# Encoder layer on eight cores: two gain rows and a block of x load later, the u blocks get buffers of their own

## The chip, the cores and the metric

One Trainium2 chip (trn2), eight cores, one launch. Each core computes the output rows of its own 128 tokens and nothing is exchanged between cores. The metric is the device time of the slowest core in microseconds. The engines of a core are TensorE (PE), VectorE (DVE), ScalarE (ACT) and GpSimd (POOL); SyncE (SP) issues most of the loads, POOL some of them. Each engine, and SP's queue of loads, works in program order and waits on semaphores.

## The reference

One layer, 1024 tokens of width 1024, fp32. Cut to its shape:

```python
def swiglu(x, w1, w2):                 # w1: 1024 x 5632, w2: 2816 x 1024
    z = x @ w1
    return (silu(z[..., :2816]) * z[..., 2816:]) @ w2

h += 0.5 * rms_norm(swiglu(rms_norm(h, ffn1_norm_pre), ffn1_w1, ffn1_w2), ffn1_norm_post)
u = rms_norm(h, mix_norm_pre)
z = u @ w_in                           # attention q, k, v | mLSTM q, k, v, output gate, gates | two branch gates
a = windowed_gqa(...) @ w_branch_attn  # 8 heads, window of 128 to each side
m = mlstm_bidirectional(...) @ w_branch_mlstm   # forward and backward scans, summed
h += rms_norm((sigmoid(g_a) * a + sigmoid(g_m) * m) @ w_out, mix_norm_post)
h += 0.5 * rms_norm(swiglu(rms_norm(h, ffn2_norm_pre), ffn2_w1, ffn2_w2), ffn2_norm_post)
h += rms_norm((p @ w_ple_proj) * sigmoid(rms_norm(h, ple_norm_pre) @ w_ple_gate), ple_norm_post)
```

## The kernel before

Every fp32 product is made of three matmuls in a reduced format: an operand is split into a high part (ScalarE, a copy with rounding) and a low part (VectorE or POOL, operand minus high part), and TensorE adds high x high, high x low and low x high.

**Stages.** The first FFN runs over all 1024 tokens on every core, since the mixer needs u of all of them: 22 hidden units in a Strassen-like scheme of seven products each (`product_pe`), then the down projection, again seven products (`DOWN_ORDER`: P1, P7, P6, P5, P4, P3, P2) of 11 steps each, 77 steps of 12 matmuls (`down_step`). A P7 step loads two w2 quarters and one hidden block, the others one and one, into twelve `down_raw` buffers. Late down steps carry the post and pre norms of finished token blocks: `post_norm(0)`, behind step 59, is the first to read `gain_a`, and `pre_norm(0)`, behind step 62, the first to read `gain_b`. The normalised u goes to SBUF (turned) and to DRAM (`u_dram`, spilled by POOL).

Then come the projections of the mixer, the mLSTM's weights and denominators (`weights_pe`, `scores_pe`), the attention (`att_pe`), the values, the branch products, the output projection, the second FFN and the last gate, all of them for the core's own 128 tokens or with few columns.

**The stream of blocks.** From the mixer on all weights come as 151 blocks of up to 512 KB in one order (`stream`, numbered b). The names of the first block of each part: `B_AQ` 0, `B_KV` 4, `B_MQ` 6, `B_MG` 10, `B_MK` 11, `B_SIG` 15 (24 gate blocks: the output gate of the mLSTM and the two branch gates), `B_UT` 39 (8 blocks of u from `u_dram`), `B_WV` 47 (8 blocks of V weights), `B_WA` 55, `B_WM` 59, `B_WO` 67, `B_PP` 75, `B_F2` 77 (66 blocks of the second FFN), `B_PG` 143. For each block SP loads it into a raw slot (`load`), ScalarE makes `w_hi` (`split_hi`, L454), VectorE or POOL makes `w_lo` (`split_lo`, L458; `split_lo_pool`, L463), and TensorE multiplies (`own_product`, L472 to L474). `w_hi` and `w_lo` have four places, so the split of block b waits until block b - 4 is consumed. The order of consumption is that of the numbers.

**Raw slots.** Blocks below `B_UT` use five slots in turn, blocks from `B_UT` on thirteen (five and eight more), blocks from `B_WM` + 4 on fifteen. A load waits until the last block in its slot is split. The first users of the eight more slots wait for the inverse denominators and for the attention's output (`r_done`, `osb_ready`), because those slots lie in its buffers.

**The order of SP's queue** is written out by hand in the sync block: the loads of the first FFN (`ffn1_sp`), then blocks 1, 2, ... in order. Ahead of block 5 (`b == RAW`, the block `B_KV` + 1) stands `stage(sp, NB - 1)`, the load of the last block of x for the residual, which waits for down step 76.

**POOL** stores the hidden sums of the first FFN (`hidden_pool`), issues the broadcast loads of `gain_a` and `gain_b` right behind the last of them, and then waits for step 76 (`mix_norm_pool`). Later it takes every second low part of the gate blocks. At the end of the attention it issues five more broadcast rows for the later norms.

**Between the gates.** In `att_pe` a step of attention on TensorE holds the scores of one head, two gate blocks (8 + 2 x step and the next), the turn of the probabilities of an earlier head and their product with V. ScalarE (`att_act`) does, in this order for each j: the copy of the turned probabilities (`keep`, L1906), the exponentials, the high parts of two blocks (up to block `B_SIG` + 13 + 2j).

Of the kernel before, what the change touches and what calls it, by code (L numbers as in the profile page):

```python
# [25 lines left out]
P = 128  # L26
# [3 lines left out]
NB = S // P  # L30
# [4 lines left out]
UNITS = FFN // P  # L35
# [53 lines left out]
B_SIG = B_MK + MH  # L89
N_SIG = 6  # L90
B_UT = B_SIG + 4 * N_SIG
B_WV = B_UT + KD
B_WA = B_WV + KD
B_WM = B_WA + 4
# [5 lines left out]
B_END = B_PG + KD  # L100
# [6 lines left out]
POOL_LO_MERGE = ()  # L107
POOL_LO = POOL_LO_NORM + POOL_LO_SIG + POOL_LO_MERGE
RAW, RAW_MORE, RAW_LAST = 5, 8, 2
B_MORE, B_LAST = B_UT, B_WM + 4  # L110

# [40 lines left out]
ITEMS_ALL = UNIT_ITEMS + 2 * STEPS  # L154
# [32 lines left out]
def build(nc, t, out):  # L187
    with ExitStack() as ctx:
        base = (nc.sbuf_base + 63) // 64 * 64

        def at(name, kb, shape, dt=F32):
            return nc.alloc_sbuf_tensor_at(name, shape, dt, offset=base + int(kb * KB))

        def sem(name):
# [35 lines left out]
        w_hi = at("w_hi", 152, [P, SPLIT, 1024], F32R)  # L230
        w_lo = at("w_lo", 168, [P, SPLIT, 1024], F32R)
        w_raw = [at(f"w_raw{n}", kb, [P, 1024]) for n, kb in enumerate((184, 192, 196, 200, 188))] + \
                [at(f"w_raw{RAW + n}", kb, [P, 1024]) for n, kb in enumerate((108, 112, 116, 120, 124, 132, 140, 144, 60, 64))]

        ident = at("ident", 204, [P, P])
        ident_r = at("ident_r", 204.5, [P, P], F32R)
# [146 lines left out]

        def raw_slot(b):

            if b < B_MORE:
                return b % RAW
            if b < B_LAST:
                return (b - B_MORE) % (RAW + RAW_MORE)
            n = (b - B_LAST) % (RAW + RAW_MORE + RAW_LAST)  # L390
            return RAW + RAW_MORE + n if n < RAW_LAST else (B_LAST - B_MORE + n - RAW_LAST) % (RAW + RAW_MORE)
# [19 lines left out]
        def step_done(step):  # L411
            return f1_done, UNIT_ITEMS + step + 1

        def load(sp, b, before=()):
            users = raw_users(b)
            for wait in before:
                sp.wait_ge(*wait)
            if users:

                sp.wait_ge(*split_done(users[-1]))  # L420
            elif b == 0:

                sp.wait_ge(*left_done(UNITS - 1, "P2"))
            elif b < RAW:

                sp.wait_ge(*down_split(FREED[b - 1]) if b - 1 < len(FREED) else (f1_lo, ITEMS_ALL))
            src = stream[b]
            nk, n = src.shape[1], src.shape[2]
            sp.dma_start(w_raw[raw_slot(b)][:, 0:nk * n].rearrange("p (k n) -> p k n", k=nk), src
                         ).then_inc(raw_loaded[raw_slot(b)], 16)  # L430

        def split_done(b):

# [3 lines left out]

        def raw_in(b):
            slot = raw_slot(b)
            before = 0  # L440
            if slot >= RAW + RAW_MORE:
                before = 1
            elif slot:
                before = len(DOWN_LOADS[slot - RAW if slot >= RAW else NB + slot % 4::DOWN_RAW]) + (slot >= RAW)
            return raw_loaded[slot], 16 * (before + len(raw_users(b)) + 1)
# [46 lines left out]
        def sems(text):  # L492
            return [sem(x) for x in text.split()]
# [12 lines left out]
        quarter_in = [sem(f"quarter_in{n}") for n in range(4)]  # L506
# [7 lines left out]
         qpad_done, qconv_step, qfeat_ready) = sems(  # L514
            "q_left kv_left zq_left rot_made q_roped k_roped q_turned k_turned qst_zero qst_ready attk_ready "
            "qpad_done qconv_step qfeat_ready")
        bias_zero, gate_zeroed, row_act, row_dve, key_left, pad_done, conv_step, keys_ready = sems(
            "bias_zero gate_zeroed row_act row_dve key_left pad_done conv_step keys_ready")
        arg_done, exp_done, s_done, a_made, den_done, den_dve, r_hi, r_done, p_made, p_sum, phi_ready, plo_ready = sems(
# [729 lines left out]
        def staged_in(i):  # L1249
# [5 lines left out]
        TURN_BEHIND = (67, 68, 71, 72)  # L1255
        STAGE_BEFORE = (36, 38, 40, 42, 70, 72, 74)
        STREAM_BEFORE = 66
        MIX_ACT = {58: (("first", 0),), 59: (("first", 1),), 61: (("second", 0),), 62: (("second", 1),), 63: (("first", 2),),
                   64: (("first", 3),), 67: (("second", 2),), 68: (("second", 3),), 71: (("keep", 0),), 72: (("keep", 1),),
                   74: (("split", 0),), 75: (("keep", 2),), 76: (("keep", 3), ("split", 1))}  # L1260
# [1295 lines left out]
        def row(name, cols=slice(None)):  # L2556
            return t[name][0:1, cols].to_broadcast([P, D])

        @block.gpsimd
        def _(pool):  # L2560
            nc.gpsimd.memset(ident[:, :], 0.0).then_inc(ident_zero, 1)
            pool.wait_ge(ident_zero, 1)
            nc.gpsimd.affine_select(out=ident[:, :], in_=ident[:, :], compare_op=ALU.not_equal, fill=1.0, base=0,
                                    pattern=[[-1, P]], channel_multiplier=1).then_inc(ident_ready, 1)
            nc.gpsimd.memset(eps[:, 0:1], EPS).then_inc(eps_ready, 1)
            nc.gpsimd.memset(eps[:, 1:2], 4.0 * EPS).then_inc(eps_ready, 1)
            nc.gpsimd.memset(ones[:, :], 1.0).then_inc(eps_ready, 1)
            nc.gpsimd.memset(gate_bias[:, :], 0.0).then_inc(bias_zero, 1)

            start_pool(pool)  # L2570
            pool.dma_start(sinks[:, :], t["attn_sink"].to_broadcast([P, AH])).then_inc(small_in, 16)
            pool.wait_ge(bias_zero, 1)
            by_head = t["b_gates"].rearrange("a (w g h) -> w (a h) g", w=2, g=2)
            for way in range(2):
                pool.dma_start(gate_bias[32 * way:32 * way + MH, :], by_head[way], allow_slow_non_contiguous=True
                               ).then_inc(small_in, 16)
            pool.dma_start(pads[:, :, :, :].rearrange("p b s n -> p (b s n)"), table("pads")).then_inc(small_in, 16)
            pool.dma_start(rope[:, :, :, :].rearrange("p b s n -> p (b s n)"), table("rope")).then_inc(small_in, 16)
            for g in range(GROUPS):
                hidden_pool(pool, g)  # L2580
            pool.dma_start(gain_a[:, :], row("ffn1_norm_post")).then_inc(gains_in, 16)
            pool.dma_start(gain_b[:, :], row("mix_norm_pre")).then_inc(gains_in, 16)
            mix_norm_pool(pool)

            pool.wait_ge(u_made, NB)
            pool.dma_start(sel_in[:, :, :].rearrange("p b n -> p (b n)"), table("sel")).then_inc(tables_in, 16)
            pool.dma_start(heads_in[:, :, :].rearrange("p b n -> p (b n)"), table("heads")).then_inc(tables_in, 16)
            pool.dma_start(order_in[:, :, :].rearrange("p b n -> p (b n)"), table("order")).then_inc(tables_in, 16)
            pool.wait_ge(spilled, 16 * NB)
            pool.dma_start(den_sel[:, :, :].rearrange("p b n -> p (b n)"), table("den")).then_inc(tables_in, 16)  # L2590
            convolve_queries(pool)
            own_columns(pool)
            for b in POOL_LO_SIG[:3]:
                split_lo_pool(pool, b)

            pool.wait_ge(*consumed(B_MK + MH - 1))
            pool.dma_start(window[:, :], table("window")).then_inc(window_in, 16)
            pool.wait_ge(row_dve, ROW_STEPS + 2)
            for b in POOL_LO_SIG[3:5]:
                split_lo_pool(pool, b)  # L2600
            pool.wait_ge(arg_done, VB)
            pool.dma_start(mlstm_gain[:, :], row("mlstm_norm")).then_inc(mgain_in, 16)
            for b in POOL_LO_SIG[5:]:
                split_lo_pool(pool, b)
            pool.wait_ge(mgain_in, 16)
            pool.wait_ge(sig_done, 1)
            gated = sig[:, 0:2, :].rearrange("p n m -> p (n m)")
            nc.gpsimd.tensor_tensor(gated, gated, mlstm_gain[:, :], ALU.mult).then_inc(gs_ready, 1)
            pool.wait_ge(gs_ready, 1)
            pool.dma_start(p_in[:, :], t["p"][:, :]).then_inc(p_loaded, 16)  # L2610

            pool.wait_ge(ot_done, 1)
            for n, name in enumerate(("mix_norm_post", "ffn2_norm_pre", "ffn2_norm_post", "ple_norm_pre",
                                      "ple_norm_post")):
                pool.dma_start(gains[n][:, :], row(name)).then_inc(own_gains, 16)

            pool.wait_ge(own_gains, 16 * 5)
            own_gains_pool(pool)
            for b in POOL_LO_MERGE:
                split_lo_pool(pool, b)  # L2620

        @block.sync
        def _(sp):
# [13 lines left out]
            for b in range(5, NB):  # L2637
                load_x(b)
            ffn1_sp(sp)
            for b in range(1, B_END):  # L2640
                if b == RAW:
                    stage(sp, NB - 1)
                if b == B_UT:
                    load(sp, b, [(spilled, 16 * NB)])
                elif b >= B_LAST and not raw_users(b):

                    load(sp, b, [consumed(B_UT + KD - 1)])
                elif b >= B_MORE and not raw_users(b):

                    load(sp, b, [(r_done, VB), (osb_ready, 1)])  # L2650
                else:
                    load(sp, b)
# [345 lines left out]
```

## Time and profile before

| | us |
|---|---|
| median of 3 runs | 1062.76 |
| the fastest of them | 1061.19 |
| the profiled execution | 1067.59 |
| span of its slowest core (core 3) | 1065.7 |
| span of its fastest core (core 2) | 1054.7 |
| PE busy on core 3 | 1030.5 |
| DVE busy | 794.1 |
| ACT busy | 547.6 |
| POOL busy | 189.4 |

One of the three runs was disturbed and took longer (1191.99 us). The span is the time from the first to the last instruction of a core; the profiled execution took 1.9 us more than its longest span. The page is of core 3. PEclk is the granted clock of TensorE as a share of its full 2.4 GHz; 0.5 is its other level, 1.2 GHz. DMA share is the mean busy share of the core's 16 DMA engines, and GB/s what they moved.

### The profile page before, as it was taken

How to read it: one execution, taken by the hardware profiler on the slowest of the kernel's cores; microseconds unless marked ns; L12 is line 12 of the kernel's file. 1: busy time of each engine (PE TensorE's matmuls, PEld its weight loads, DVE VectorE, ACT ScalarE, POOL GpSimd, SP SyncE). 2: the span in 40 equal slices, each digit the busy share in tenths (PEclk: the TensorE clock that was granted, in tenths of full speed). 3: DMA queues.
4: the chain of work that ended last, by engine and by line, in shares of the span. 5: the costliest groups of instructions: out<-in, count | busy, mean ns of one | idle time of the engine just before them, and what ended most of it. 6: DMA issues, size and time to landing. Idle time of an engine off the chain costs nothing.

```text
span 1065.7 us, 13588 instructions; the slowest of 8 cores (1054.7 to 1065.7 us)
## 1 busy us (share of the span) xinstructions
PE 1030.5 (97%) x4813; PEld 850.9 (80%) x4813; DVE 794.1 (75%) x1067; ACT 547.6 (51%) x849; POOL 189.4 (18%) x164
## 2 busy tenths in 40 slices
PE   7999999999999999999999999999899999999987
PEld 5788888888888888887888888898677889778775
DVE  6857666766766766675878797877977837999887
ACT  7533333333333333344434476655365746688676
POOL 2602202221220220220000000036244323000000
PEclk9999999999999999999999999999999999999999
DMA  7024333423424333499887675694154399999992
GB/s 218 22 81 118 105 84 109 129 79 106 122 74 115 119 107 82 153 243 274 259 264 217 191 216 160 187 250 146 47 163 153 120 251 306 310 312 316 316 326 97
DMA packets 128036, 185.10 MB, mean 174 GB/s; under 512 B 8827, under 2 KB 65201, under 8 KB 127970
## 3 DMA queue, kind: packets, MB, share of 16 engines
q1 hardware_dynamic: 119522, 153.98, 49.0%
q0 software_dynamic: 8448, 30.27, 8.8%
q8 instruction: 38, 0.62, 0.3%
q14 instruction: 28, 0.23, 0.1%
HBM read 159.31 MB, written 24.90 MB: 173 GB/s over the span
## 4 chain that ended last, share of the span: by engine, by line
PE 80%; DVE 10%; DMA 5%; ACT 3%; issue 1%; SPq 0%; DVEq 0%; ACTq 0%
PE acc L472 25%; PE acc L474 25%; PE acc L473 25%; DVE w_lo L458 3%; DMA w_raw<-ffn_w 3%; DVE keys L1616 2%; DMA down_raw<-ffn_w 2%; ACT w_hi L454 1%; PE acc L791 1%; PE acc L1778 1%; PE acc L1772 1%; PE acc L2314 1%; DMA w_raw<-w_in 1%; PE acc L1372 1%; PE acc L1876 0%
## 5 line engine op out<-in xcount | busy, mean ns | idle before, releaser
L458 DVE TENSOR_TENSOR w_lo<-w_raw,w_hi 128x1024 fp32r<-128x1024 f32 x135 | 172.3, 1299 | 42.7 <-ACT w_hi L454 41.0
L454 ACT ACTIVATE w_hi<-w_raw 128x1024 fp32r<-128x1024 f32 x150 | 156.4, 1057 | 68.2 <-PE acc L474 43.8
L472 PE MATMUL acc<-S_hi,item_hi 128*128 128x512 f32 x336 | 130.7, 389 | 0.0
L473 PE MATMUL acc<-S_lo,item_hi 128*128 128x512 f32 x336 | 130.7, 389 | 0.0
L474 PE MATMUL acc<-S_hi,item_lo 128*128 128x512 f32 x336 | 130.7, 389 | 0.0
L472 PE MATMUL acc<-item_hi 128*128 128x512 f32 x308 | 121.0, 393 | 2.4 <-DVE item_lo L910 2.4
L473 PE MATMUL acc<-item_lo,item_hi 128*128 128x512 f32 x308 | 120.6, 391 | 0.0
L474 PE MATMUL acc<-item_hi,item_lo 128*128 128x512 f32 x308 | 120.4, 391 | 0.0
L910 DVE TENSOR_TENSOR item_lo<-item_f,item_hi 128x512 fp32r<-128x512 f32 x85 | 73.0, 859 | 60.9 <-ACT item_hi L895 60.9
L472 PE MATMUL acc<-A_hi,item_hi 128*128 128x512 f32 x284 | 112.9, 398 | 0.7 <-DVE A_lo L709 0.7
L474 PE MATMUL acc<-A_hi,item_lo 128*128 128x512 f32 x284 | 111.9, 394 | 0.0
L473 PE MATMUL acc<-A_lo,item_hi 128*128 128x512 f32 x284 | 111.8, 394 | 0.0
L895 ACT ACTIVATE item_hi<-down_raw 128x512 fp32r<-128x512 f32 x110 | 67.0, 626 | 69.9 <-PE acc L474 60.7
L910 DVE TENSOR_TENSOR item_lo<-down_raw,item_hi 128x512 fp32r<-128x512 f32 x110 | 78.1, 729 | 25.4 <-ACT item_hi L895 25.0
L910 DVE TENSOR_TENSOR item_lo<-quarter,item_hi 128x512 fp32r<-128x512 f32 x67 | 62.2, 929 | 25.6 <-ACT item_hi L895 25.6
L472 PEld LDWEIGHTS acc<-S_hi,item_hi 128*128 128x128 f32 x336 | 63.1, 188 | 13.2
L474 PEld LDWEIGHTS acc<-S_hi,item_lo 128*128 128x128 f32 x336 | 63.1, 188 | 13.1
L473 PEld LDWEIGHTS acc<-S_lo,item_hi 128*128 128x128 f32 x336 | 63.1, 188 | 13.0
L472 PEld LDWEIGHTS acc<-item_hi 128*128 128x128 f32 x308 | 58.1, 189 | 14.8 <-DVE item_lo L910 2.8
L895 ACT ACTIVATE item_hi<-quarter 128x512 fp32r<-128x512 f32 x67 | 42.2, 630 | 51.6 <-PE acc L474 51.6
L474 PEld LDWEIGHTS acc<-item_hi,item_lo 128*128 128x128 f32 x308 | 58.2, 189 | 12.3
L473 PEld LDWEIGHTS acc<-item_lo,item_hi 128*128 128x128 f32 x308 | 58.2, 189 | 12.0
(366 smaller groups left out, 2114.5 us busy)
## 6 DMA issues: line engine op xcount, KB each, us to landing
w_raw<-ffn_w SPq DMA_DIRECT2D x66, 512.0 KB, 14.5
w_raw<-w_in SPq DMA_DIRECT2D x46, 512.0 KB, 5.9
quarter<-ffn_w SPq DMA_DIRECT2D x88, 256.0 KB, 4.1
down_raw<-ffn_w SPq DMA_DIRECT2D x88, 256.0 KB, 5.6
down_raw<-hid_dram SPq DMA_DIRECT2D x77, 256.0 KB, 4.7
hid_dram<-hid_sum POOLq DMA_DIRECT2D x11, 1024.0 KB, 6.0
hid_dram<-hid_f POOLq DMA_DIRECT2D x11, 512.0 KB, 3.2
x_in<-x SPq DMA_DIRECT2D x8, 512.0 KB, 10.2
```

The costliest lines, as they stand in the source:

```text
L454: nc.scalar.activation(w_hi[:, b % SPLIT, :], w_raw[raw_slot(b)][:, :], ACT.Copy).then_inc(whi_ready, 1)
L458: nc.vector.tensor_tensor(w_lo[:, b % SPLIT, :], w_raw[raw_slot(b)][:, :], w_hi[:, b % SPLIT, :].bitcast(F32), ALU.subtract).then_inc(wlo_ ...
L472: nc.tensor.matmul(acc, a_hi, b_hi, start=first, stop=False, skip_group_check=more)
L473: nc.tensor.matmul(acc, a_hi, b_lo, start=False, stop=False, skip_group_check=more)
L474: return nc.tensor.matmul(acc, a_lo, b_hi, start=False, stop=last, skip_group_check=more)
L791: mm = nc.tensor.transpose(turn_place(i)[:, k * P:(k + 1) * P], turn_source(x, b)[:, k * P:(k + 1) * P], ident[:, :])
L895: nc.scalar.activation(item_hi[:, m % SLOTS, :], item_source(m), ACT.Copy).then_inc(f1_hi, FIRST_SLOT + 1 if m == FIRST_SLOT else 1)
L910: nc.vector.tensor_tensor(item_lo[:, m % SLOTS, :], item_source(m), item_hi[:, m % SLOTS, :].bitcast(F32), ALU.subtract).then_inc(f1_lo, F ...
L1372: mm = nc.tensor.transpose(turned_place(i)[:, k * P:(k + 1) * P], u_tok[:, ORDER[i], k * P:(k + 1) * P], ident[:, :])
L1616: nc.vector.scalar_tensor_tensor(out=keys[:, h, :, cols], in0=src, scalar=tap(k, MH + h), in1=keys[:, h, :, cols], op0=ALU.mult, op1=ALU.a ...
L1772: mm = nc.tensor.matmul(bank(VB + b)[:, h * P:(h + 1) * P], keys[:, h, b, :], q_feat[:, h, :], start=True, stop=True)
L1778: mm = nc.tensor.matmul(DEN, den_sel[:, v, MH - 1 - h:MH - 1 - h + ROWS], weighed[:, v, h * P:(h + 1) * P], start=(v == 0 and h == 0), sto ...
```

## The change

1. POOL waits for down step 44 (`ROWS_BEHIND`) before it issues the broadcast loads of `gain_a` and `gain_b`.
2. SP takes the loads in the order of the list `LOADS` and no longer in the order of the numbers. Up to block `B_SIG` + 12 it is the same. Then gate blocks 13 to 23 alternate with other blocks: u block 0 follows gate block 13, u block 1 gate block 14, and so on to u block 7 behind gate block 20; behind gate blocks 21, 22 and 23 come V blocks 5, 6 and 7. The rest follows in order. The order of consumption is unchanged.
3. The last block of x (`stage(sp, NB - 1)`) stands ahead of block 7 instead of block 5.
4. The eight u blocks have eight raw slots of their own (`w_raw` gets eight more places, at 0 to 28 KB). Each is used once. Their arrival is counted on semaphores of earlier stages that are free by then (`once_in`). The wide ring of slots starts at `B_WV` (`B_MORE`), and the places of its eight more slots are put in another order.
5. Waits: a u block's load waits for the spills of u and for `den_done` (the denominators' last product), because the new places lie in the keys and rows that this product and the steps before it read. V blocks 5 to 7 wait for `den_dve` 5.

```diff
@@ -107,7 +107,14 @@
 POOL_LO_MERGE = ()
 POOL_LO = POOL_LO_NORM + POOL_LO_SIG + POOL_LO_MERGE
 RAW, RAW_MORE, RAW_LAST = 5, 8, 2
-B_MORE, B_LAST = B_UT, B_WM + 4
+B_MORE, B_LAST = B_WV, B_WM + 4
+
+ONCE = B_WV - B_UT
+
+LOADS = list(range(1, B_SIG + 13))
+for _n in range(11):
+    LOADS += [B_SIG + 13 + _n, B_UT + _n if _n < ONCE else B_WV + RAW + _n - ONCE]
+LOADS += [b for b in range(B_WV, B_END) if b not in LOADS]
 
 
 
@@ -230,7 +237,8 @@
         w_hi = at("w_hi", 152, [P, SPLIT, 1024], F32R)
         w_lo = at("w_lo", 168, [P, SPLIT, 1024], F32R)
         w_raw = [at(f"w_raw{n}", kb, [P, 1024]) for n, kb in enumerate((184, 192, 196, 200, 188))] + \
-                [at(f"w_raw{RAW + n}", kb, [P, 1024]) for n, kb in enumerate((108, 112, 116, 120, 124, 132, 140, 144, 60, 64))]
+                [at(f"w_raw{RAW + n}", kb, [P, 1024]) for n, kb in enumerate((140, 144, 132, 124, 116, 120, 112, 108, 60, 64,
+                                                                                                  0, 4, 16, 20, 8, 12, 24, 28))]
 
         ident = at("ident", 204, [P, P])
         ident_r = at("ident_r", 204.5, [P, P], F32R)
@@ -383,8 +391,10 @@
 
         def raw_slot(b):
 
+            if b < B_UT:
+                return b % RAW
             if b < B_MORE:
-                return b % RAW
+                return RAW + RAW_MORE + RAW_LAST + b - B_UT
             if b < B_LAST:
                 return (b - B_MORE) % (RAW + RAW_MORE)
             n = (b - B_LAST) % (RAW + RAW_MORE + RAW_LAST)
@@ -427,7 +437,7 @@
             src = stream[b]
             nk, n = src.shape[1], src.shape[2]
             sp.dma_start(w_raw[raw_slot(b)][:, 0:nk * n].rearrange("p (k n) -> p k n", k=nk), src
-                         ).then_inc(raw_loaded[raw_slot(b)], 16)
+                         ).then_inc(raw_in(b)[0], 16)
 
         def split_done(b):
 
@@ -437,6 +447,9 @@
 
         def raw_in(b):
             slot = raw_slot(b)
+            if B_UT <= b < B_WV:
+                signal, counted = once_in[b - B_UT]
+                return signal, counted + 16
             before = 0
             if slot >= RAW + RAW_MORE:
                 before = 1
@@ -514,6 +527,9 @@
          qpad_done, qconv_step, qfeat_ready) = sems(
             "q_left kv_left zq_left rot_made q_roped k_roped q_turned k_turned qst_zero qst_ready attk_ready "
             "qpad_done qconv_step qfeat_ready")
+
+        once_in = ((quarter_in[0], 16 * (UNITS + 1)),) + tuple((x, 16 * (UNITS + 2)) for x in quarter_in[1:]) + (
+            (silu_done, 2 * UNITS), (prod_done, 2 * UNITS), (f1_lo, ITEMS_ALL), (f1_hi, ITEMS_ALL))
         bias_zero, gate_zeroed, row_act, row_dve, key_left, pad_done, conv_step, keys_ready = sems(
             "bias_zero gate_zeroed row_act row_dve key_left pad_done conv_step keys_ready")
         arg_done, exp_done, s_done, a_made, den_done, den_dve, r_hi, r_done, p_made, p_sum, phi_ready, plo_ready = sems(
@@ -1255,6 +1271,8 @@
         TURN_BEHIND = (67, 68, 71, 72)
         STAGE_BEFORE = (36, 38, 40, 42, 70, 72, 74)
         STREAM_BEFORE = 66
+
+        ROWS_BEHIND = 44
         MIX_ACT = {58: (("first", 0),), 59: (("first", 1),), 61: (("second", 0),), 62: (("second", 1),), 63: (("first", 2),),
                    64: (("first", 3),), 67: (("second", 2),), 68: (("second", 3),), 71: (("keep", 0),), 72: (("keep", 1),),
                    74: (("split", 0),), 75: (("keep", 2),), 76: (("keep", 3), ("split", 1))}
@@ -2578,6 +2596,7 @@
             pool.dma_start(rope[:, :, :, :].rearrange("p b s n -> p (b s n)"), table("rope")).then_inc(small_in, 16)
             for g in range(GROUPS):
                 hidden_pool(pool, g)
+            pool.wait_ge(*step_done(ROWS_BEHIND))
             pool.dma_start(gain_a[:, :], row("ffn1_norm_post")).then_inc(gains_in, 16)
             pool.dma_start(gain_b[:, :], row("mix_norm_pre")).then_inc(gains_in, 16)
             mix_norm_pool(pool)
@@ -2637,11 +2656,13 @@
             for b in range(5, NB):
                 load_x(b)
             ffn1_sp(sp)
-            for b in range(1, B_END):
-                if b == RAW:
+            for b in LOADS:
+                if b == RAW + 2:
                     stage(sp, NB - 1)
-                if b == B_UT:
-                    load(sp, b, [(spilled, 16 * NB)])
+                if B_UT <= b < B_WV:
+                    load(sp, b, [(spilled, 16 * NB), (den_done, 1)])
+                elif B_WV + RAW <= b < B_WV + RAW + 3:
+                    load(sp, b, [(den_dve, 5)])
                 elif b >= B_LAST and not raw_users(b):
 
                     load(sp, b, [consumed(B_UT + KD - 1)])
```

## Rows read from the trace of the kernel before

**Rows 1.** Spans of the cores and their mean granted clock (cores view).
```profile
core 3: 1065.7 us, clock 0.988
...
core 7: 1055.7 us, clock 0.995
```

**Rows 2.** Stretches, core 3: us, busy PE PEld DVE ACT POOL, PEclk, DMA share, GB/s.
```profile
480.00:500.00 20.00, 17.62 (x71) 14.06 (x70) 11.51 (x18) 8.78 (x14) 0.00 (x0) 0.91 1.00 258
660.00:700.00 40.00, 38.23 (x234) 34.65 (x233) 33.69 (x37) 26.80 (x49) 5.05 (x8) 0.96 0.71 198
915.00:1000.00 85.00, 82.45 (x381) 66.41 (x380) 77.59 (x81) 65.92 (x75) 0.00 (x0) 1.00 1.00 312
1000.00:1047.00 47.00, 42.14 (x213) 33.81 (x211) 38.65 (x41) 34.23 (x41) 0.00 (x0) 0.96 0.96 314
```

**Rows 3.** Chain of work that ended last: start us, us, what.
```profile
471.92 16.90 DMA down_raw<-ffn_w
...
675.78 7.27 DMA w_raw<-w_in
...
1019.62 10.04 DMA w_raw<-ffn_w
...
1032.00 0.61 DVE ht_lo L2447
```

**Rows 4.** DMA issues: names, queue, count, size, median us to landing.
```profile
gain_b<-mix_norm_pre POOLq DMA_DIRECT2D x1, 512.0 KB, 18.6
```

**Rows 5.** Three shorter stretches, core 3, the same columns.
```profile
480.00:485.00 5.00, 5.00 (x24) 4.13 (x23) 1.99 (x3) 1.02 (x2) 0.00 (x0) 1.00 0.99 161
580.00:590.00 10.00, 10.00 (x46) 8.28 (x45) 9.11 (x13) 3.35 (x6) 0.00 (x0) 1.00 0.45 142
846.00:852.00 6.00, 6.00 (x35) 5.09 (x34) 4.04 (x9) 3.64 (x5) 0.00 (x0) 1.00 0.01 3
```

**Rows 6.** Waits of PE, core 3, 805 to 1060 us: total us, times, longest.
```profile
PE acc L472 <- DVE w_lo L458: 3.7, 8, 0.7
PE acc L472 <- DVE ht_lo L2447: 1.8, 1, 1.8
...
PE acc L1869 <- ACT prob_t L1906: 0.8, 1, 0.8
```

**Rows 7.** Waits of ACT, core 3, 975 to 1040 us.
```profile
ACT w_hi L454 <- DMA w_raw<-ffn_w: 14.9, 25, 1.4
```

**Rows 8.** Timeline of PE, core 3: first matmuls of down steps 0 and 1.
```profile
457.79 0.39 PE L472 MATMUL acc<-item_hi 128*128 128x512 f32 x1
...
460.51 0.39 PE L472 MATMUL acc<-item_hi 128*128 128x512 f32 x1
```

**Rows 9.** Line L429, the block loads, issued from 950 to 990 us.
```profile
DMA to landing us min/median/max: 13.3/15.2/19.4
```

**Rows 10.** Line L429, the block loads, issued from 786 to 846 us.
```profile
DMA to landing us min/median/max: 3.7/4.8/6.3
```

**Rows 11.** Timeline of PE, core 3: denominators' last product; a head's probabilities times V.
```profile
803.74 1.96 PE L1778 MATMUL acc<-weighed,den_sel 128*64 128x128 f32 x16
...
835.75 0.78 PE L1876 MATMUL acc<-att_v,prob_t 128*128 128x64 f32 x6
```

**Rows 12.** Timeline of ACT, core 3: split of gate block 23, next probability copy.
```profile
831.12 1.06 ACT L454 ACTIVATE w_hi<-w_raw 128x1024 fp32r<-128x1024 f32 x1 [0.39 <-DMA w_raw<-w_in]
...
832.61 0.46 ACT L1906 COPY prob_t<-acc 128x384 f32<-128x384 f32 x1
```

**Rows 13.** DMA view, core 3, 806 to 850 us: GB/s in 40 slices.
```profile
GB/s 0 7 0 0 0 0 0 35 298 143 45 331 404 365 412 346 222 257 17 2 58 305 112 0 43 210 352 335 197 367 411 402 73 0 0 0 0 15 0 0
```

**Rows 14.** Waits of PE, core 7, 805 to 1060 us.
```profile
PE acc L472 <- DVE w_lo L458: 2.3, 6, 0.6
PE acc L1821 <- DVE weighed L1826: 1.4, 1, 1.4
PE acc L472 <- DVE ht_lo L2447: 1.4, 2, 0.7
```

## The prediction, made before the changed kernel was run

> **What bounds the kernel now.** I read the spans of the cores first, then the busy time by stretch, then the chain of work that ended last, and for each place it names the waits and the timeline. The cores end at two levels: some near core 3's 1065.7 us, the others near core 7's 1055.7 us [rows 1]. The time of a run is that of the slowest core, so the first question is what the slow kind waits for and the fast kind does not. TensorE is busy almost all the time, even in the poor stretch from 915 to 1000 us for 82.45 of 85 us, so only its idle time and the time it spends at the lower clock can be won [rows 2].
>
> Four places stand out on core 3, the slowest.
>
> (a) From 480 to 500 us, where the second product of the first FFN's down projection starts, TensorE is busy for 17.62 of 20 us at a clock of 0.91: 2.4 us idle, and 0.09 x 20 = 1.8 us lost to the lower level of 1.2 GHz that follows [rows 2]. The chain shows why: a quarter of w2 was issued at 471.92 and landed 16.90 us later [rows 3]. In the same microseconds POOL's two broadcast rows are in flight, 512 KB each, the later one landing after 18.6 us [rows 4]. While they run, the DMA engines are fully busy and yet move only 161 GB/s [rows 5]. Sum 4.2 us.
>
> (b) From 660 to 700 us TensorE is idle for 1.8 us, and the clock is 0.96, 1.6 us more [rows 2]. The chain passes there through a block of w_in issued at 675.78 that took 7.27 us [rows 3]: it is B_KV+1, which stands in SyncE's queue behind the block of x that waits for the last down product. Sum 3.4 us.
>
> (c) In the attention, among the branch gates, TensorE waits 0.8 us for a copy of the probabilities; ScalarE's splits of the first blocks of u stand ahead of that copy [rows 6].
>
> (d) In the second FFN ScalarE waits 25 times for loads, 14.9 us in all, from 975 us on [rows 7]. From 805 us on TensorE waits 3.7 us for w_lo, of which I leave 0.9 us to waits that come before 955 us, and 1.8 us for ht_lo [rows 6]. The ht_lo wait comes of a load too: the chain goes from one issued at 1019.62 with 10.04 us straight to it [rows 3]. The clock over 1000 to 1047 us is 0.96, 1.9 us [rows 2]. Sum 2.8 + 1.8 + 1.9 = 6.5 us. The DMA engines are full in this part, at 312 GB/s, while from 846 to 852 us they moved 3 GB/s [rows 2, 5].
>
> **The change part by part.**
>
> *The two rows wait for step 44.* They leave the stretch of (a). At the 161 GB/s seen there their 1.05 MB held the DMA engines for 6.5 us, at 312 GB/s it would be 3.4 us. So the quarter lands 3.4 to 6.5 us earlier, and 2.4 us is enough: gain 4.2 us. A down step is 460.51 - 457.79 = 2.72 us [rows 8], so step 44 ends at 457.8 + 45 x 2.72 + 4.2 = 584 us, where the DMA engines are busy to 0.45 and move 142 GB/s [rows 5]. The first reader of gain_a stands behind step 59, 41 us later, against a landing of 18.6 us. Behind the new wait POOL has these two loads and then work that waits for step 76 anyway. Cost nothing; with this cover gone it would be the 4.2 us again at another place.
>
> *The block of x goes behind two more blocks.* B_KV+1 and the first block of the mLSTM queries no longer stand behind the wait for step 76. Their slots are freed by the splits of the first two blocks, which lie before it, so they leave some 3 to 6 us earlier, and TensorE was late by 1.8 us only. Gain 3.4 us on core 3. The block of x itself leaves when step 76 is done, as before: nothing.
>
> *The u blocks and three blocks of V go between the gate blocks.* This has two effects, of opposite sign.
>
> The gain is in the tail. The hole at 846 us is filled: 11 blocks, 5.8 MB, 18 us at 312 GB/s, are in SBUF before the later norms' gains and the other V blocks compete. A load takes a median of 15.2 us in the second FFN and 4.8 us between the gates [rows 9, 10]. The difference, 10 us, is the queue, and the head start lets it drain before the second FFN starts. There a block takes 1.68 us at 312 GB/s, and TensorE needs half a down step for it, 1.36 us: it loses 0.32 us a block, over the some 35 blocks from 975 to 1034 us 11 us. The 10 us cover nearly all. Gain 6.5 us on core 3, and 0.8 us for (c). The ring of slots limits how far the loads run ahead, so I keep back 1 us.
>
> The cost is at 806 to 843 us. The first u load waits for den_done, which the last product of the denominators sets at 803.74 + 1.96 = 805.7 us [rows 11]. SyncE's queue is in order, so gate block 14 and all behind it, which were loaded from 794 us on, now stand behind that wait. From there u and gate blocks alternate, and gate block 23, the last, is twentieth in line. One load alone takes 3.7 us [rows 10], so it lands at 809.4 + 19 s, with s the time of one block. ScalarE splits it ahead of the probability copy that TensorE needs next: the split started at 831.12, the copy ended at 832.61 + 0.46 = 833.07, TensorE took it up at 835.75 [rows 11, 12]. About 2.5 us were free, so TensorE's delay is 809.4 + 19 s - 833.6 = 19 s - 24.2. Bounds for s: the busiest slices of this stretch move 412 GB/s, 1.27 us, no delay [rows 13]; the full tail 312 GB/s, 1.68 us, delay 7.7 us [rows 2]. Both kinds of core will run this stretch at once, with full queues, which is nearer to the second row; I take 1.55 us, delay 5.3 us. It comes in about four pieces of 1.3 us. Core 7 has a single wait of 1.4 us [rows 14], short of the 1.8 us that cost clock in (b); pieces that long would cost 1.7 us each, at the upper bound three of them, 5 us.
>
> The Trainium skill, HBM Reference, section Access, says that the two cores of a pair share one memory domain and get about 358 GB/s each when both stream. By that figure s would be an estimated 1.46 us and the delay 3.6 us. The trace gives 312 GB/s in its full tail, below the page.
>
> The added waits for the spills and for den_dve cost nothing: the spills are waited for on VectorE before the key convolutions, long before, and the queue reaches the three V blocks after sixteen more loads.
>
> **Sum.** Core 3: 1065.7 - 4.2 - 3.4 - 6.5 - 0.8 = 1050.8. Core 7 lacks (a) and (b) and has 2.3 - 0.9 = 1.4 us on w_lo, 1.4 us on ht_lo and 1.4 us in (c): 1055.7 - 4.2 = 1051.5 [rows 1, 14]. So both kinds meet near 1051.5. With 5.3 for the gates and 1 kept back the span is 1057.8. The profiled execution took 1067.6 us for its span of 1065.7, 1.9 more: 1059.7, 7.9 us less than before. The median of the runs, 1062.8, lies 4.8 us below that execution. If that offset stays the result is 1054.9; if it came of larger stalls on the slow cores it is 1059.7. I take 1057.
>
> **Rivals.**
>
> *The gate loads hide (15%).* s is 1.27 us and there is no delay. For it: slices of 412 GB/s. Against: the partner core's queue was not full then. Time 1057 - 5.3 = 1051.7.
>
> *The head start is lost (15%).* The five later gain rows, which still leave when the attention ends, hold the DMA engines as the two rows did in (a), or the ring holds the loads back, and (d) stays. For it: 161 GB/s while two such rows ran. Against: 11 blocks less stand in the queue beside them. Time 1057 + 5.5 = 1062.5, no change.
>
> *Slower (10%).* The alternation makes the loads the bound between the gates, with three pieces that cost clock. It decides where 1051.5 + 1 + 19 s - 24.2 + 5 reaches 1065.7, at s = 1.71 us; at 2.0 us (262 GB/s) the span is 1071, a time of 1068 to 1073. For it: 258 GB/s over 480 to 500 us [rows 2]. Against: there broadcast rows were in the mix, here none are.
>
> *The rows do not free (a) (5%).* The product that starts there takes three quarters a step and fills the DMA engines by itself. The wait stays, on slow cores alone: 1057 + 3 = 1060.
>
> **How the numbers follow.** The forecast (both kinds of core alike, 1054 to 1060) has 55%. The range goes from a little below the first rival to a little above the second: 1050 to 1064. A measurement here tells about 2%, 21 us, from no change. No sum above gains that much: faster 0.03. The slower rival gets there only at s near 2.8 us: 0.03. Within 2%: 0.94.
>
> **What would show it.** Right: the cores' spans within 4 us of each other; TensorE busy throughout 480 to 500 and 660 to 700 us; ScalarE's waits for loads in the second FFN mostly gone and landings there well under 15 us at its start; TensorE waiting some 5 us in all between 815 and 845 us, for prob_t or w_lo. Wrong: landings of 15 us all through the second FFN and the wait for ht_lo still there; no waits between the gates, or over 9 us of them.

## The result, and the profile after

| | kernel before | changed kernel |
|---|---|---|
| time, median of the runs made side by side | 1063.25 us | 1070.06 us |
| span of the slowest core, profiled execution | 1065.7 us (core 3) | 1067.5 us (core 7) |
| spans of all cores | 1054.7 to 1065.7 us | 1060.8 to 1067.5 us |

The ratio is 1.0061, with an interval of 1.0045 to 1.0077: some 7 us slower, where some 6 us faster had been forecast. That is within 2%, and above the range. The kernel before is itself not the same on every chip (medians of 1062.5 to 1068.0 us), so each ratio below is against runs on the same chip. Four of the kernels below ran first on a chip that granted the clock at 0.90 to 0.94 throughout, where the kernel before took 1118.0 us; the readings below rest on their later runs at the full clock.

First the spans of the changed kernel (cores view), to be held against [rows 1].

```profile
core 3: 1063.2 us, clock 0.989
...
core 7: 1067.5 us, clock 0.987
```

Core 3, of the slow kind before, gained 2.5 us, and core 7, of the fast kind, lost 11.8. The two levels came closer, 6.7 us apart where they were 11.0 and where the forecast wanted 4, but they did so near the upper one. The stretches of core 3 that answer to [rows 2]:

```profile
480.00:500.00 20.00, 20.00 (x90) 16.57 (x89) 14.05 (x23) 10.77 (x18) 0.00 (x0) 1.00 0.94 278
660.00:700.00 40.00, 39.84 (x270) 36.76 (x270) 37.55 (x42) 28.38 (x58) 8.38 (x14) 1.00 0.78 234
...
1000.00:1047.00 47.00, 45.78 (x244) 39.04 (x243) 43.01 (x46) 36.92 (x44) 0.00 (x0) 1.00 0.92 298
```

TensorE is busy for 20.00 of 20 us where it had 17.62, for 39.84 of 40 where it had 38.23, and the granted clock is 1.00 in all three, where it had been 0.91 and 0.96. The wins (a), (b) and (d) are there. The landings of the block loads issued from 950 to 990 us on core 3, against [rows 9]:

```profile
DMA to landing us min/median/max: 5.4/8.1/12.8
```

So the time went elsewhere. The waits of TensorE on core 7 from 805 us on, against [rows 14]:

```profile
PE acc L1887 <- ACT prob_t L1924: 7.4, 3, 3.9
PE acc L485 <- POOL w_lo L476: 1.3, 1, 1.3
```

They all lie between the branch gates, as the timeline of TensorE on core 7 from 816 to 840 us shows (in brackets the idle time ahead of an instruction, and what ended it):

```profile
817.09 0.49 PE L485 MATMUL acc<-w_hi,own_hi 128*128 128x512 f32 x1 [1.34 <-POOL w_lo L476]
822.62 0.88 PE L1887 MATMUL acc<-ident,prob 128*128 128x128 f32 x3 [3.88 <-ACT prob_t L1924]
830.17 0.53 PE L1887 MATMUL acc<-ident,prob 128*128 128x128 f32 x3 [0.25 <-ACT prob_t L1924]
838.22 0.87 PE L1887 MATMUL acc<-ident,prob 128*128 128x128 f32 x3 [3.24 <-ACT prob_t L1924]
```

Together 8.7 us. The probability copy is late because ScalarE, which works in order, waits ahead of it for a gate block (timeline of ScalarE, core 7; the splits at 820.57 and 835.65 us stand ahead of the two long waits):

```profile
820.57 1.06 ACT L467 ACTIVATE w_hi<-w_raw 128x1024 fp32r<-128x1024 f32 x1 [3.37 <-DMA w_raw<-w_in]
822.01 0.47 ACT L1924 COPY prob_t<-acc 128x384 f32<-128x384 f32 x1
...
835.65 1.06 ACT L467 ACTIVATE w_hi<-w_raw 128x1024 fp32r<-128x1024 f32 x1 [3.01 <-DMA w_raw<-w_in]
...
841.29 1.06 ACT L467 ACTIVATE w_hi<-w_raw 128x1024 fp32r<-128x1024 f32 x1 [1.54 <-DMA w_raw<-w_in]
```

The last of these splits, at 841.29 us, is that of gate block 23, twentieth in the queue from the first u load on; no wait of TensorE comes behind this one. The first u load is issued at 801.25 us:

```profile
801.25 0.37 SPq L439 DMA_DIRECT2D w_raw<-u_dram  x1
```

The chain of waits that ended last now passes through two of these loads, where [rows 3] had one of w2, one of w_in and one of the second FFN:

```profile
802.68 10.82 DMA w_raw<-w_in
...
818.84 16.79 DMA w_raw<-w_in
```

And the same microseconds by stretch on core 7, with granted clock, DMA share and GB/s as the last three columns:

```profile
806.00:812.00 6.00, 6.00 (x26) 4.66 (x25) 4.46 (x9) 4.07 (x7) 2.49 (x1) 1.00 0.95 282
812.00:818.00 6.00, 4.66 (x22) 3.36 (x21) 2.26 (x7) 2.72 (x4) 2.37 (x1) 1.00 0.98 301
818.00:824.00 6.00, 2.12 (x11) 1.67 (x10) 2.49 (x7) 2.52 (x5) 2.30 (x1) 0.75 0.97 277
824.00:830.00 6.00, 5.92 (x19) 4.22 (x18) 2.13 (x3) 2.98 (x5) 0.83 (x2) 0.68 1.04 355
830.00:836.00 6.00, 4.81 (x24) 3.70 (x24) 4.61 (x7) 2.05 (x5) 1.58 (x1) 1.00 0.97 285
836.00:842.00 6.00, 3.78 (x13) 3.10 (x14) 4.22 (x7) 4.45 (x8) 2.35 (x1) 0.67 0.93 334
842.00:850.00 8.00, 8.00 (x35) 6.51 (x34) 6.88 (x10) 6.60 (x13) 4.77 (x2) 0.82 0.77 255
```

Two things are to be seen. The DMA engines are full from 806 to 842 us, share 0.93 to 1.04, and move (282 + 301 + 277 + 355 + 285 + 334) / 6 = 306 GB/s: a block of 524,288 bytes costs 1.71 us. And with each of the two long waits the granted clock falls to 0.50, that is 1.2 GHz, for a while. A stretch loses its length times (1 - clock): 6 x 0.25 + 6 x 0.32 + 6 x 0.33 + 8 x 0.18 = 6.8 us. By half microseconds the clock is at 0.50 from 821.0 us on, while TensorE still waits until 822.62; these 1.6 us are in both sums, so 0.8 us come off: 6.0 us. The stage then costs 8.7 + 6.0 = 14.7 us on core 7. Its length says the same without any sum: from the first to the last product of w_hi with own_hi it takes 91.2 us where it took 75.8 before, 15.3 us more. On all eight cores it takes 85.0 to 91.3 us, where it took 74.5 to 76.2. The forecast's floor (its sum without a cost between the gates) of 1051.5 and the 14.7 make 1066.2; the span was 1067.5, and 1.6 us of waits for w_lo and ht_lo, which the floor had put at nothing, are left on this core from 850 us on.

### The profile page after: what moved, and what is told of

The parts are those of the page before. It is cut to its first block, busy times and chain, and to the rows that moved or that the text cites. A ratio compares the mean times of both kernels' runs of the same rounds, so it can differ in the third digit from the quotient of the medians.

```text
span 1067.5 us, 13592 instructions; the slowest of 8 cores (1060.8 to 1067.5 us)
## 1 busy us (share of the span) xinstructions
PE 1030.8 (97%) x4813; PEld 852.4 (80%) x4813; DVE 788.9 (74%) x1067; ACT 547.5 (51%) x849; POOL 186.4 (17%) x164
## 4 chain that ended last, share of the span: by engine, by line
PE 80%; DVE 11%; DMA 4%; ACT 3%; issue 2%; SPq 0%; POOL 0%; DVEq 0%; ACTq 0%
PE acc L485 25%; PE acc L487 25%; PE acc L486 25%; DVE w_lo L471 3%; DMA w_raw<-w_in 3%; DVE keys L1634 2%; PE acc L807 1%; ACT w_hi L467 1%; PE acc L1796 1%; PE acc L1790 1%; PE acc L2332 1%; DMA down_raw<-ffn_w 1%; DMA x_in<-x 0%; PE acc L1894 0%; DVE x_in L717 0%
## 5 line engine op out<-in xcount | busy, mean ns | idle before, releaser
L471 DVE TENSOR_TENSOR w_lo<-w_raw,w_hi 128x1024 fp32r<-128x1024 f32 x135 | 164.0, 1244 | 44.8 <-ACT w_hi L467 43.2
L926 DVE TENSOR_TENSOR item_lo<-down_raw,item_hi 128x512 fp32r<-128x512 f32 x110 | 78.4, 730 | 35.1 <-ACT item_hi L911 34.6
```

The source lines that it names most:

```text
L471: nc.vector.tensor_tensor(w_lo[:, b % SPLIT, :], w_raw[raw_slot(b)][:, :], w_hi[:, b % SPLIT, :].bitcast(F32), ALU.subtract).then_inc(wlo_ ...
L926: nc.vector.tensor_tensor(item_lo[:, m % SLOTS, :], item_source(m), item_hi[:, m % SLOTS, :].bitcast(F32), ALU.subtract).then_inc(f1_lo, F ...
```

## The experiments

The theory after the result: the loads between the gates cost what their bytes cost, while the DMA engines are full and the gate blocks have no slack; everything else in the change is won. The first rival was the order of the queue: gate block 14 and all behind it wait in SyncE's queue for the denominators, and then each for a slot. A second was that reads of u, which the core has written itself, are slow. A third asked whether the second FFN's gain needs the start between the gates.

| kernel | blocks of u or V between the gates | time (us) | ratio to before | interval |
|---|---|---|---|---|
| u behind the gates | 0 | 1056.1 | 0.9896 | 0.9876 to 0.9916 |
| u begun only | 8, an eighth of each | 1057.8 | 0.9910 | 0.9882 to 0.9938 |
| one behind eighteen | 1 | 1059.4 | 0.9974 | 0.9964 to 0.9984 |
| five behind eighteen | 5 | 1066.8 | 1.0002 | 0.9988 to 1.0015 |
| the change | 8 + 3 | 1070.1 | 1.0061 | 1.0045 to 1.0077 |
| u from w_in | 8 + 3 | 1070.7 | 1.0027 | 1.0012 to 1.0042 |
| alternation alone | 8 + 3 | 1071.0 | 1.0088 | 1.0070 to 1.0107 |
| rows and x alone | as before | 1064.8 | 0.9968 | 0.9956 to 0.9981 |

### The u blocks behind all the gate blocks

```diff
-LOADS = list(range(1, B_SIG + 13))
-for _n in range(11):
-    LOADS += [B_SIG + 13 + _n, B_UT + _n if _n < ONCE else B_WV + RAW + _n - ONCE]
+LOADS = list(range(1, B_WV)) + [B_WV + RAW + n for n in range(3)]
```

> The kernel after with the u blocks and the three of V behind all the gate blocks, once more, where TensorE's clock is granted in full and loads can be late. Theory (what the kernel after loses between the gates is all that it loses; a start of the u loads after the gates leaves the second FFN its gain): the floor of 1051.5 us plus at most 2, a time of 1053 to 1057. Rival (the second FFN's gain hangs on the loads that start before 840 us): ht_lo and w_lo waits of some 5 us return, time 1058 to 1062.

Measured: 1056.1 us, 0.9896. The spans run from 1049.2 to 1053.8 us, and the waits of TensorE on core 7 from 805 to 860 us are down to

```profile
PE acc L1837 <- DVE weighed L1842: 0.9, 2, 0.6
PE acc L1877 <- DVE att L1951: 0.2, 1, 0.2
```

From 950 us on core 3 waits 1.2 us once for ht_lo and never for w_lo. The place of eleven loads in the queue is the only difference from the change, and it is worth 14 us of time, 1.7% by the ratios; the stage between the gates takes 74.4 to 76.6 us on the eight cores again. This version is faster than both kernels, by 1.0% against the one before. A start between the gate blocks is not needed: the u loads are issued from 822.5 to 827.5 us on core 7, behind block 23, and from 842 to 850 us the DMA share is 1.02 all the same, where the kernel before had 0.25 on that core. Since these loads still start before 840 us, the rival as it was written, that the gain hangs on such a start, is not settled by this run.

### Only the beginnings of the u blocks between the gates

Here the queue's order and its waits stay, and the bytes go: each u load brings 16 partitions at its place, and the other 112 behind the gates, with the three blocks of V.

```diff
-    LOADS += [B_SIG + 13 + _n, B_UT + _n if _n < ONCE else B_WV + RAW + _n - ONCE]
+    LOADS += [B_SIG + 13 + _n] + ([B_UT + _n] if _n < ONCE else [])
+LOADS += list(range(B_UT, B_WV)) + [B_WV + RAW + _n for _n in range(3)]
...
-            sp.dma_start(w_raw[raw_slot(b)][:, 0:nk * n]...
+            sp.dma_start(w_raw[raw_slot(b)][part, 0:nk * n]...
...
+                    load(sp, b, [(spilled, 16 * NB), (den_done, 1)],
+                         slice(0, 16) if begun.count(b) == 1 else slice(16, P))
```

> The kernel after, where each u load in the alternation brings 16 of its 128 partitions and the rest follows behind the gate blocks, where the clock is granted in full. Theory A (bytes): the gate blocks land as fast as they did before, waits of TensorE between the gates under 2.5 us, a ratio of 0.988 to 0.994. Theory B (order: standing behind the denominators and a slot): waits of 6 us or more, a ratio of 1.001 to 1.007.

Measured: 0.9910, in the place of theory A. Core 1, the slowest, waits for

```profile
PE acc L1840 <- DVE weighed L1845: 2.5, 4, 1.1
PE acc L1888 <- ACT prob_t L1925: 0.7, 1, 0.7
```

The wait for a probability copy is 0.7 us against 7.4. With 2.5 us of waits for VectorE the sum is 3.4 us, more than the 2.5 of theory A and well short of the 6 of theory B. Standing behind the denominators and the slots costs little: 1.7 us of time against the kernel above, where the two intervals overlap, and a stage of 75.9 to 78.4 us. The bytes do it.

### One block, and five

```diff
+LOADS = list(range(1, B_SIG + 19)) + [B_UT] + list(range(B_SIG + 19, B_UT))
+LOADS += [B_UT + n for n in range(1, ONCE)] + [B_WV + RAW + n for n in range(3)]
```

> The kernel after with a single u block, the first, between gate blocks 18 and 19; the other seven and the three of V follow behind the last gate block. With none between them the time was 1056.1 us, with five 1066.8. Theory (each u block costs the time of its own transfer, 1.8 to 2.2 us, as the gate blocks have next to no slack): 1057.5 to 1059. Rival (a single block fits into the slack of blocks 20 to 22, and only a row of them costs): 1055.5 to 1057.

```diff
+LOADS = list(range(1, B_SIG + 19))
+for _n in range(5):
+    LOADS += [B_UT + _n, B_SIG + 19 + _n]
+LOADS += [B_UT + n for n in range(5, ONCE)] + [B_WV + RAW + n for n in range(3)]
```

> The kernel after, where gate blocks 14 to 18 go ahead of the first u block and only five u blocks stand between gate blocks, one ahead of each of the last five; the other three and the blocks of V follow. Theory A (bytes, and a backlog that builds up from block to block): with a slot's wait between the pairs no backlog builds, each gate block is late by one u block of some 2 us at most, and TensorE waits 2 to 3 us in all: a ratio of 0.991 to 0.996. Rival (the cost goes with the number of u blocks between): five elevenths of 12 to 16 us, 5.5 to 7, a ratio of 0.995 to 0.999.

Both cost more than either theory had it: 1059.4 and 1066.8 us against 1056.1. These three were not run on the same chip. By the ratios one block costs 0.8%, some 8 us, and five cost 1.1%, some 11 us; by the stage's length on the eight cores (74.9 to 82.8 us and 82.1 to 88.1 us) one block costs from nothing to 7 us, and five cost 6 to 14. One block makes one wait, on core 4:

```profile
823.57 0.87 PE L1886 MATMUL acc<-ident,prob 128*128 128x128 f32 x3 [3.50 <-ACT prob_t L1923]
```

and that wait brings the clock down (core 4, by stretch):

```profile
818.00:824.00 6.00, 2.50 (x12) 1.81 (x11) 2.00 (x3) 2.51 (x6) 1.38 (x1) 0.85 0.99 297
824.00:830.00 6.00, 6.00 (x21) 4.73 (x20) 5.96 (x8) 4.18 (x9) 3.35 (x2) 0.58 1.01 291
```

3.5 us of waiting and 6 x 0.15 + 6 x 0.42 = 3.4 us at the lower clock, of which 0.7 fall into the wait itself: 6.2 us for a single block, nearly as much as the change gains in the second FFN. Core 0 of the same execution escaped with 1.2 us of waits in all, and ended at 1049.7 us. With five blocks core 0 waits twice, 6.4 us, and the DMA engines are full from 818 us on. So my rule "a block costs its transfer" failed too: the price is paid in whole waits with the clock behind them. How much of it comes of ScalarE's order, with the copy behind the split, is open: no run puts the copy ahead.

### u read from w_in

The eight u loads read other blocks of w_in of the same shape, so the values are others; all else is the change.

```diff
+            if B_UT <= b < B_WV:
+                src = stream[B_SIG + (b - B_UT)]
+                nk, n = src.shape[1], src.shape[2]
```

> The kernel after, where the u blocks' loads read blocks of w_in of the same shape in place of u: the values are others, bytes, order and waits are those of the kernel after. Theory A1 (512 KB cost the same from anywhere): landings stay 1.9 to 2.1 us apart, TensorE waits some 8 us between the gates, a ratio of 1.003 to 1.008. Theory A2 (reads of u, which the core has written itself, are the slow half): landings 1.4 us apart or less, waits under 3 us, a ratio of 0.989 to 0.995.

Measured: 1070.7 us; the changed kernel had 1070.1. On core 5 TensorE waits 7.2 us for probability copies and 1.7 for w_lo. The ratio, 1.0027, lies just below the range expected; the kernel before took 1067.6 us on this chip, and the changed kernel was not run on it. The stage's length needs no such comparison: 86.1 to 92.7 us on the eight cores, against 85.0 to 91.3 with u itself. The source of the loads is not the cause.

### Each half of the change alone

Parts one and two, that is points 1 and 3 of the list of changes, on the kernel before:

```diff
+            pool.wait_ge(*step_done(44))
...
-                if b == RAW:
+                if b == RAW + 2:
                     stage(sp, NB - 1)
```

> The kernel before with parts one and two alone, where the clock is granted in full. Theory (what these parts win at 488 and 685 us is won for good, on the slow kind of core): core 3's kind loses 7.6 us and the time falls by 5 to 8 us against the kernel before, a ratio of 0.992 to 0.996; the waits of the second FFN stay. Rival (the second FFN takes it back): a ratio of 0.998 to 1.002. The difference to the kernel with the u blocks behind the gates (0.9896) is what part three is worth without its alternation: 3 to 7 us by the theory.

Part three alone (points 2, 4 and 5), that is the changed kernel without those lines:

> The kernel after with parts one and two undone, where the clock is granted in full. Theory (stages add up: the slow kind of core keeps its 5 to 7 us at 488 and 685 us, every core loses 12 to 16 us between the gates, and the second FFN is then free of waits): the time is 1074 to 1078, a ratio of 1.006 to 1.011. Rival (cores that come apart in the first FFN don't read between the gates at the same time, so their loads are faster there): a ratio of 1.000 to 1.004.

The rows and x alone gave 0.9968, 3 us, half of what was expected. The waits at 488 and 685 us were gone (TensorE busy 20.00 of 20 and 39.84 of 40 us on core 3), but little of the 7.6 us lasts. Against the kernel before, core 3 starts the gate products 4.9 us earlier (758.2 and 763.1 us), reaches the first product with o_hi 3.3 us earlier (897.1 and 900.4) and ends 2.3 us earlier (1063.4 and 1065.7). The rival named the second FFN; the trace shows 1.0 us lost behind that product and 4.3 ahead of it. The waits of the second FFN stay, 5.4 us where the kernel before had 5.0 from 950 us on. Core 3, waits of TensorE from 950 us on:

```profile
PE acc L472 <- DVE w_lo L458: 4.5, 10, 0.7
PE acc L472 <- DVE ht_lo L2447: 0.9, 2, 0.7
```

The same on core 2, which came there 3.3 us earlier (first product with o_hi at 893.7 us):

```profile
PE acc L472 <- DVE ht_lo L2447: 1.9, 2, 1.6
```

The alternation alone gave 1.0088, inside what the stages add up to, with a time 3 us below the expected one. From 0.9968 to 0.9896 the rest of the change without its alternation, the u blocks' own buffers above all, is worth 0.7%, 7 to 8 us.

### Four of these kernels at a low clock

The first runs of four of the kernels stand beside one another only. Rows and x alone:

> The kernel before with parts one and two alone: the two broadcast rows wait for down step 44 and the block of x goes two blocks later; the u blocks load as before. Theory (the waits near 488 and 685 us were the only ones these parts touch): core 3's 1065.7 us loses 4.2 + 3.4 and comes to about 1058, core 7 stays near 1055.7; the time falls by 5 to 8 us, to 1055 to 1058. Rival (what is won there is waited for again in the second FFN's tail): within 2 us of the kernel before.

The alternation alone:

> The kernel after with parts one and two undone: only the u blocks' own buffers and the alternation are left. Theory (the alternation costs 12 to 16 us between the gates on every core and gives 4 to 7 us back in the second FFN): core 3's kind takes its 7.6 us at 488 and 685 us on top of the 1063 it has in the changed kernel, 1071 us, so the time is 1072 to 1075, 9 to 12 us over the kernel before. Rival (the cost belongs to cores that now arrive together, and falls off again where they arrive apart): 1062 to 1067.

The u blocks behind the gates:

> The kernel after with the u blocks and the three of V behind all the gate blocks, in their own buffers still. Theory A (the DMA engines are the bound in the alternation) and theory B (the order of the queue is) both want the waits between the gates gone: the floor of 1051.5 us plus at most 2 for a smaller head start, a time of 1053 to 1057. Rival (the second FFN's gain hangs on the loads that start before 840 us): ht_lo and w_lo waits of some 5 us return, time 1058 to 1062.

The u blocks begun only:

> The kernel after, where each u load in the alternation brings only 16 of its 128 partitions; the other 112 follow behind the last gate block, and the three blocks of V too. The queue's order and its waits for the denominators and the slots are those of the kernel after, the bytes between the gates are nearly halved. Theory A (bytes: each block costs its transfer time): the waits between the gates shrink from 8.7 us to under 2.5 and the clock stays up, time 1053 to 1058. Theory B (order: gate block 14 and all behind it wait for the denominators, and each next one for a slot): the waits stay at 6 us or more, time 1064 to 1071.

Measured, in this order: 1119.1, 1129.7, 1117.6 and 1119.5 us. None of the times expected can be held against these, as they were worked out for the full clock, and nothing here rests on them.

## Why the prediction was wrong

**Places (a) and (b), 7.6 us: right on core 3, too much for the slowest core.** No wait is left at either, and the rival that the rows do not free (a) is out. Core 3 starts the gate products at 755.9 us in the changed kernel, 7.2 us earlier than before. But the last core to start them gained only 4.5 us (core 3 at 763.1 before, core 7 at 758.6 after): the four cores that had been early there started between 0.2 us earlier and 2.5 us later than before. The prediction took their first part as unchanged. Why they moved is open.

**Place (d), 6.5 us on core 3: right.** On core 3 ScalarE does not wait for a load at all from 975 to 1040 us, where [rows 7] had 14.9 us; TensorE's wait for ht_lo is 0.6 us, and the clock is full. The rival that the head start is lost is out. The mechanism was a little off: the head start need not begin ahead of the last gate block. Place (c), 0.8 us, lies between the gates and can't be told apart from the cost there.

**The floor, 1050.8 and 1051.5 us: right to some 2 us.** With the alternation taken out cores 3 and 7 end at 1050.3 and 1053.8 us.

**The cost between the gates, 5.3 us: this step failed, in three terms.** First "I take 1.55 us" for s, the time of a block. The rows gave 1.27 and 1.68 as bounds, and the prediction itself said that the stretch was nearer to the second, the full tail; then it took a value between them. The DMA engines were full and moved 306 GB/s, 1.71 us a block, at the bound of the full tail and slightly beyond. Second, the first block of the row: the sum gave it the 3.7 us of one load alone, with nothing in flight; the landings of line L439 issued from 801 to 829 us on core 7 are

```profile
DMA to landing us min/median/max: 5.5/13.7/16.8
```

so even the quickest took 5.5. With the place of the last split the s of the formula comes to (841.29 - 801.25 - 3.7) / 19 = 1.91 us (1.82 with 5.5 for the first block), and 19 s - 24.2 = 12.1 us of delay in place of 5.3. Third, "about four pieces of 1.3 us", taken as too short to cost clock. The gate blocks are split between ScalarE's copies in a fixed order, and the delay did not spread evenly; it came as 1.3, 3.9, 0.25 and 3.2 us, and the two long ones cost 6.0 us of clock. At its own upper bound the prediction had 7.7 + 5 = 12.7 us, near the 14.7 that came, but gave this bound no part in its range.

**The step from the span to the time: a smaller miss.** Of the 13 us between 1057 and 1070, 9.7 are the span (1057.8 forecast, 1067.5 measured). Some 2.7 are what the prediction took off because the median before lay 4.8 us below the profiled execution. After the change the two are level, 1069.9 us for the profiled execution and 1070.1 for the median.

The Trainium skill, HBM Reference, section Specifications (TRN2) (the prediction put it under Access), has about 358 GB/s for each of two cores that both stream, and hence the estimate of 1.46 us a block. The trace disagrees: 306 GB/s on core 7 with the DMA engines full.

**The rivals.** The one that ended slower, at 10%, is what happened: the alternation makes the loads the bound between the gates, with pieces that cost clock, two on core 7 where it had three. It was to decide at s = 1.71 us and give 1068 to 1073 us at s = 2.0; it gave 1070.1 us at 1.91. The 55% for the forecast stood on the one number that no row of the stage itself could give, the rate with both queues full. A term of 19 s moves by 7.8 us between the bounds of s; with that in the sum the slower case deserved the larger chance.

## What to carry to other kernels

A load that is moved forward into a stage with idle DMA engines on average can still stand ahead of loads that this stage needs at once. Look at the slack of each load there, from its landing to its use, before anything is put in front of it: where there is none (ScalarE already waited 0.39 us for gate block 23 before the change [rows 12]), put the early loads behind the last urgent one, not between. Price a delay on a busy TensorE as the wait and the clock that follows it, and where a cost is a count times a rate, take the rate of the stretch whose engines are full.

## What had not been expected of the hardware

One block of 512 KB, 1.7 us at 306 GB/s, in front of five others made a wait of 3.5 us and 2.7 us more at the lower clock. In the five kernels with a block or more between the gates that ran at the full clock, the earlier of two neighbouring cores (0 and 1, 2 and 3, 4 and 5, 6 and 7) took less time there in 18 of 20 pairs, by 1.6 to 8 us; in the other two the cores were level (0.1 and 0.3 us). From the timeline of TensorE in the changed kernel, first to last product of w_hi with own_hi (74.5 to 76.2 us before the change):

| cores | earlier core: start, length (us) | later core: start, length (us) |
|---|---|---|
| 0 and 1 | 756.1, 85.0 | 757.8, 91.3 |
| 3 and 2 | 755.9, 86.3 | 757.6, 89.3 |
| 5 and 4 | 755.6, 86.3 | 757.1, 89.7 |
| 6 and 7 | 756.6, 86.8 | 758.6, 91.2 |

In the kernel with rows and x alone the second FFN shows the same: core 2 without a wait for w_lo and core 3 with ten. In the changed kernel the lead was 1.5 to 2.0 us. The Trainium skill, HBM Reference, section Specifications (TRN2), says that the two cores of a domain share its bandwidth, which would fit; no run here takes a neighbour's loads away, so this stays open.
